# Projection weights of a streaming encoder layer: where they are loaded, where they are cast, and when zero rows are written

## The diff under test

w_u, w_v and w_qk were loaded by GpSimd's queue, which casts from float32 to bfloat16 on the way; now the sync engine's hardware queue loads them as float32 into space that lies free at that time, and VectorE casts them. The eight forget columns leave w_vf and come with the small inputs. The zero rows of qT and kT, two memsets of 64 x 16384 bfloat16 ahead of the first chunk, become two memsets of 64 x 8 x 256 float32 for each chunk of rows; the first pair stands after the last weight cast, and those of chunks 1 to 3 in step 2 of their chunk. The x tiles of chunk 1 are normed in later steps (squares in steps 3, 4, 6, 7 where they were in 0, 2, 4, 5), and bank 7 holds all their sums. The host packs w_qk as two halves.

```diff
-    w_u=(4, 128, 8, 256), w_qk=(128, 8, 1024), w_vf=(128, 8, 520),
+    w_u=(4, 128, 8, 256), w_qk=(2, 128, 4, 1024), w_v=(128, 8, 512),
...
-SMALL_A = dict(cT=(0, 40), b_adaT=(48, 48), n1gT=(96, 8), n2gT=(112, 8), bf_bc=(128, 8), ones=(144, 128))
+SMALL_A = dict(cT=(0, 40), b_adaT=(48, 48), n1gT=(96, 8), n2gT=(112, 8), bf_bc=(128, 8), ones=(144, 128), w_f=(272, 64))
...
+    z.at = 130560
+    w_qk32_1, kT32 = z((4, 1024), F32), arena[:, 130560 // 4:163328 // 4].rearrange("p (h t) -> p h t", h=NH)
+    z.at = 163328
...
+    z.at = 13312
+    w_v32, w_qk32_0 = z((8, 512), F32), z((4, 1024), F32)
+    qT32 = arena[:, 13312 // 4:46080 // 4].rearrange("p (h t) -> p h t", h=NH)
...
-    w_qk, w_vf = z((8, 1024), BF16), z((8, 520), BF16)
+    w_qk, w_v, w_f = z((8, 1024), BF16), z((8, 512), BF16), z((64,), BF16)
...
-    SQ_AT, SUM_AT, FIN_AT = (0, 2, 4, 5), (1, 3, 4, 5), (2, 4, 5, 6)
+    def steps_of(j):
+
+        return ((3, 4, 6, 7), (3, 5, 6, 7), (4, 6, 7, 7)) if j == 0 else ((0, 2, 4, 5), (1, 3, 4, 5), (2, 4, 5, 6))
...
+        for c in range(4):
+            e.wait_ge(*at("wa_cast", W_ORDER.index(c)))
+            e.dma_start(out=wa32[c], in_=I["w_u"][c]).then_inc(*sig(f"w_u{c}", by=16))
         e.dma_start(out=small_b, in_=I["small_b"]).then_inc(*sig("consts_2", by=16))
-        for t in range(4, 7):
+        e.wait_ge(*at("w_u_cast", 1))
+        e.dma_start(out=w_v32, in_=I["w_v"]).then_inc(*sig("w_v", by=16))
+        load_x(4)
+        e.wait_ge(*at("mod", 7))
+        e.wait_ge(*at("mod", 6))
+        e.dma_start(out=w_qk32_1, in_=I["w_qk"][1]).then_inc(*sig("w_qk1", by=16))
+        e.wait_ge(*at("w_u_cast", 3))
+        e.dma_start(out=w_qk32_0, in_=I["w_qk"][0]).then_inc(*sig("w_qk0", by=16))
+        for t in range(5, 7):
...
+            order = ((None, 7), (0, None), (1, 8), (2, None), (None, 9), (3, 10)) if j == 0 else (
+                (None, 4 * j + 7), (None, 4 * j + 8), (0, 4 * j + 9), (1, 4 * j + 10), (2, None), (3, None))
+            for c, t in order:
...
-        e.wait_ge(*at("wa6"))
-        for c in range(4):
-            e.dma_start(out=w_u[:, c], in_=I["w_u"][c]).then_inc(*sig(f"w_u{c}", by=16))
-        e.dma_start(out=w_vf, in_=I["w_vf"]).then_inc(*sig("w_vf", by=16))
-        e.wait_ge(*at("wa_cast", 7))
-        for hh in range(2):
-            e.dma_start(out=w_qk[:, 4 * hh:4 * hh + 4], in_=I["w_qk"][:, 4 * hh:4 * hh + 4]).then_inc(
-                *sig("w_qk", by=16))
...
+        e.tensor_copy(out=w_f, in_=w_f32).then_inc(*sig("w_f"))
...
+        def cast_u(c):
+            e.wait_ge(*at(f"w_u{c}"))
+            e.tensor_copy(out=w_u[:, c], in_=wa32[c]).then_inc(*sig("w_u_cast", c))
+
+        def zero_rows(j):
+
+            for heads in (qT32, kT32):
+                e.memset(heads[64:128, :, 256 * j:256 * j + 256], 0.0).then_inc(*sig("qk_pad", j))
+
+        cast_u(0)
+        cast_u(1)
...
-        e.wait_ge(*at("wa_cast", 7))
-        for heads in (qT, kT):
-            e.memset(heads[64:128], 0.0).then_inc(*sig("qk_pad"))
...
-            if i == 0:
-                e.wait_ge(*at("qk_pad"))
+            if i < 16 and i % 4 == 0:
+                e.wait_ge(*at("qk_pad", i // 4))
...
+                if j == 0 and s < 2:
+                    cast_u(2 + s)
+                elif j == 0 and s == 2:
+                    e.wait_ge(*at("w_v"))
+                    e.tensor_copy(out=w_v, in_=w_v32).then_inc(*sig("w_v_cast"))
+                elif j == 0 and s == 3:
+                    for hh, w32 in ((1, w_qk32_1), (0, w_qk32_0)):
+                        e.wait_ge(*at(f"w_qk{hh}"))
+                        e.tensor_copy(out=w_qk[:, 4 * hh:4 * hh + 4], in_=w32).then_inc(*sig("w_qk_cast", hh))
+                    for hh in range(2):
+                        e.wait_ge(*at("w_qk_cast", hh))
+                    e.wait_ge(*at("w_v_cast"))
+                    zero_rows(0)
+                elif 0 < j < 4 and s == 2:
+                    zero_rows(j)
...
-                e.wait_ge(*at(f"w_u{c}"))
+                e.wait_ge(*at("w_u_cast", c))
...
-                e.wait_ge(*at("w_qk"))
-                e.wait_ge(*at("w_vf"))
+                e.wait_ge(*at("w_qk_cast"))
+                e.wait_ge(*at("w_v_cast"))
...
-            if c == 0 and j < 4:
+            if c == 0 and 0 < j < 4:
...
-            if i % 4 == 0 and i < 12:
+            if i in (4, 8):
...
-                e.wait_ge(*at("w_vf"))
+                e.wait_ge(*at("w_f"))
```

More of the change, by code:

```diff
@@ L29 @@
     sconv=(128, 4, 4, 30), w_ada=(24, 128, 8, 256),
-    w_u=(4, 128, 8, 256), w_qk=(128, 8, 1024), w_vf=(128, 8, 520),
+    w_u=(4, 128, 8, 256), w_qk=(2, 128, 4, 1024), w_v=(128, 8, 512),
     w_out=(128, 8, 1024), w_gu=(11, 128, 2, 8, 256), w_down=(128, NF, 1024),
-    small_a=(128, 272), small_b=(128, 1648), small_c=(128, 416),
+    small_a=(128, 336), small_b=(128, 1648), small_c=(128, 416),
 )
-SMALL_A = dict(cT=(0, 40), b_adaT=(48, 48), n1gT=(96, 8), n2gT=(112, 8), bf_bc=(128, 8), ones=(144, 128))
+SMALL_A = dict(cT=(0, 40), b_adaT=(48, 48), n1gT=(96, 8), n2gT=(112, 8), bf_bc=(128, 8), ones=(144, 128), w_f=(272, 64))
 SMALL_B = dict(gqk=(0, 1024), triU=(1024, 128), triLs=(1152, 128), triUb=(1280, 64), masks=(1344, 128),
@@ L119, in emit @@
     z = Zone(0, 13312)
-    small_a, small_b, small_c = z((272,), F32), z((1648,), F32), z((416,), BF16)
-    cT, b_adaT, n1gT, n2gT, bf_bc, ones = (small_a[:, o:o + n] for o, n in SMALL_A.values())
+    small_a, small_b, small_c = z((336,), F32), z((1648,), F32), z((416,), BF16)
+    cT, b_adaT, n1gT, n2gT, bf_bc, ones, w_f32 = (small_a[:, o:o + n] for o, n in SMALL_A.values())
     gqk, triU, triLs, triUb, masks, conv_wG, conv_bT, ln_gT, ln_bT = (small_b[:, o:o + n] for o, n in SMALL_B.values())
@@ L126, in emit @@
     nln_g, nln_b = z((4,), F32), z((4,), F32)
-    eps_t, one_t = z((1,), F32), z((1,), F32)
+    eps_one = z((2,), F32)
+    eps_t, one_t = eps_one[:, 0:1], eps_one[:, 1:2]
     mod = z((6, 8, 5), F32)
@@ L283, in sum_bank @@
     def sum_bank(t):
-        return 6 + t % 2 if t < 4 else (4, 5, 7, 7)[t % 4]
+        return 6 + t % 2 if t < 4 else 7 if t < 8 else (4, 5, 7, 7)[t % 4]
     def bank_of(*event):
@@ L319, in sync_program @@
         for j in range(4):
-            for c, t in ((None, 4 * j + 7), (None, 4 * j + 8), (0, 4 * j + 9), (1, 4 * j + 10), (2, None), (3, None)):
+            order = ((None, 7), (0, None), (1, 8), (2, None), (None, 9), (3, 10)) if j == 0 else (
+                (None, 4 * j + 7), (None, 4 * j + 8), (0, 4 * j + 9), (1, 4 * j + 10), (2, None), (3, None))
+            for c, t in order:
                 if c is not None:
@@ L480, in gpsimd_program @@
                 for c, t in enumerate(nxt):
-                    if SQ_AT[c] == s:
+                    if steps_of(j)[0][c] == s:
                         tree(t, sqx, "xsq", "")
@@ L672, in scalar_program @@
                 for c, t in enumerate(nxt):
-                    if SQ_AT[c] == s:
+                    if steps_of(j)[0][c] == s:
                         square(t)
                 for c, t in enumerate(nxt):
-                    if FIN_AT[c] == s:
+                    if steps_of(j)[2][c] == s:
                         root(t, rstd[t % 2], sum_bank(t), "")
@@ L1187, in qkv @@
             for kc in range(8):
-                m = mm(bank(4)[0:R], hv[:, kc], w_vf[:, kc, 0:512], kc == 0, kc == 7)
+                m = mm(bank(4)[0:R], hv[:, kc], w_v[:, kc], kc == 0, kc == 7)
             m.then_inc(*sig("v_ps", i))
@@ L1219, in forget @@
                 for kc in range(8):
-                    m = mm(bank(7)[0:R, 8 * c:8 * c + 8], hT[j % 2][:, kc, 128 * c:128 * c + R], w_vf[:, kc, 512:520],
+                    m = mm(bank(7)[0:R, 8 * c:8 * c + 8], hT[j % 2][:, kc, 128 * c:128 * c + R], w_f[:, 8 * kc:8 * kc + 8],
                            kc == 0, kc == 7)
@@ L1244, in tensor_program @@
                 for c, t in enumerate(nxt):
-                    if SUM_AT[c] == s:
-                        norm_sum(t, sqx, sum_bank(t), "", *(("mod", 7) if j == 0 and c < 2 else ("vout", t - 5) if c == 0
+                    if steps_of(j)[1][c] == s:
+                        norm_sum(t, sqx, sum_bank(t), "", *(("aug_dve.cum", 0) if j == 0 and c == 0 else ("rstd_act.ln", t - 1) if j == 0
+                                                            else ("vout", t - 5) if c == 0
                                                             else ("qT", t - 6) if c == 1 else ("aug_dve.cum", j) if c == 2
@@ L1566 @@
         w_u=f(np.concatenate([ua, ug], 3).transpose(2, 0, 1, 3, 4).reshape(4, 128, 8, 256)),
-        w_qk=f(wi[:, :, 1024:2048]), w_vf=f(wi[:, :, 2048:2568]),
+        w_qk=f(wi[:, :, 1024:2048].reshape(128, 2, 4, 1024).transpose(1, 0, 2, 3)), w_v=f(wi[:, :, 2048:2560]),
         w_out=f(by_row(w_out[0])), w_gu=f(gu.transpose(3, 0, 1, 2, 4)), w_down=f(by_row(w_down[0])),
@@ L1582 @@
             sconv=f(state_conv[0, sb].transpose(2, 0, 1).reshape(4, 128, 4, 30).transpose(1, 0, 2, 3)),
```

(4 more changed lines are left out.)

## What the kernel has to compute

```python
def _mixer_inputs(x, shift, scale, norm1_g, w_in, b_f, q_norm_g, k_norm_g):
    h = _rmsnorm(x, norm1_g) * (1 + scale) + shift
    z = h @ w_in                       # 1024 -> 2 x 512 (u) + 3 x 512 (q, k, v) + 8 (f)
    u_a, u_g, q, k, v, f = jnp.split(z, ...)
    u = u_a * jax.nn.sigmoid(u_g)
    q = _rmsnorm(q.reshape(b, t, N_HEADS, HEAD_DIM), q_norm_g)
    k = _rmsnorm(k.reshape(b, t, N_HEADS, HEAD_DIM), k_norm_g)
    logf = jax.nn.log_sigmoid((f + b_f).astype(jnp.float32))
    return u, q, k, v, logf
```

## Baseline

| | us |
|---|---|
| median of 3 runs (1187.48 to 1190.08) | 1189.05 |
| the profiled execution | 1187.75 |
| its span, slowest core | 1186.2 |
| busy: TensorE matmul | 983.8 |
| busy: ScalarE | 442.0 |
| busy: VectorE | 429.5 |
| busy: GpSimd | 191.3 |

### One profiled run, no edit

The page is one execution under the profiler, slowest core; times in us unless marked ns, Lnnn a source line. Parts: engine busy times, 40 slices in busy tenths (PEclk is TensorE's granted clock), DMA queues, the critical chain, the costliest instruction groups (busy, mean ns, idle before and its releaser), DMA issues.

```text
span 1186.2 us, 20728 instructions; the slowest of 8 cores (1181.2 to 1186.2 us)
## 1 busy us (share of the span) xinstructions
PE 983.8 (83%) x7279; PEld 499.5 (42%) x7400; DVE 429.5 (36%) x786; ACT 442.0 (37%) x779; POOL 191.3 (16%) x278
## 2 busy tenths in 40 slices
PE   0137879798588687877689888999999999999998
PEld 0113434345344343433345564444444444444453
DVE  2685565654232424344425653112112212111111
ACT  2106666665345667575824553111111111100000
POOL 2304445424422222221100000000000000000000
PEclk9988989898699797988779999999999999999999
DMA  9951221101947574651297120196222110333311
GB/s 285 246 100 54 90 72 72 63 37 74 82 111 137 112 150 100 127 82 28 51 225 303 72 81 1 36 161 115 49 43 42 37 36 1 104 120 124 124 55 62
DMA packets 55253, 114.51 MB, mean 97 GB/s; under 512 B 20976, under 2 KB 29680, under 8 KB 51568
## 3 DMA queue, kind: packets, MB, share of 16 engines
q0 software_dynamic: 8208, 41.55, 20.3%
q1 hardware_dynamic: 46368, 67.43, 18.5%
q10 hardware_dynamic: 576, 4.19, 1.1%
HBM read 118.78 MB, written 26.33 MB: 122 GB/s over the span
## 4 chain that ended last, share of the span: by engine, by line
PE 59%; ACT 15%; DVE 11%; issue 9%; DMA 2%; POOL 1%; SPq 1%; ACTq 1%; DVEq 0%; POOLq 0%
PE ps L1128 58%; DVE arena L793 2%; DVE arena L829 2%; ACT arena L609 2%; DVE arena L917 2%; ACT arena L705 2%; ACT arena L645 1%; ACT arena L591 1%; ACT arena L738 1%; DMA arena<-xt 1%; ACT arena L741 1%; ACT arena L654 1%; SPq L360 1%; ACT arena L629 1%; DMA arena<-arena 1%
## 5 line engine op out<-in xcount | busy, mean ns | idle before, releaser
L1128 PE MATMUL ps<-arena 128*128 128x512 bf16 (+9 forms) x6943 | 963.3, 308 | 181.9 <-ACT arena L705 39.7
L1128 PEld LDWEIGHTS ps<-arena 128*128 128x128 bf16 (+3 forms) x7064 | 479.7, 105 | 658.6 <-issue 309.1
L705 ACT ACTIVATE arena<-ps 128x1024 bf16<-128x1024 f32 (+1 forms) x160 | 140.2, 893 | 95.5 <-PE ps L1128 94.5
L1101 DVE TENSOR_TENSOR arena<-ps,arena 128x512 bf16<-128x512 f32 (+1 forms) x110 | 63.6, 596 | 242.0 <-PE ps L1128 241.8
L766 ACT ACTIVATE arena<-ps 128x512 f32<-128x512 f32 (+1 forms) x110 | 57.4, 522 | 249.0 <-PE ps L1128 248.2
L1120 DVE SCALAR_TENSOR_TENSOR arena<-ps,arena 128x512 f32<-128x512 f32 x32 | 23.9, 750 | 127.7 <-PE ps L1128 117.4
L560 POOL DMA_DIRECT2D arena<-w_gu x11 | 5.8, 531 | 378.5 <-PE ps L1128 378.5
L609 ACT ACTIVATE arena<-arena 128x128 bf16<-128x128 f32 x112 | 46.1, 482 | 51.6 <-DVE arena L793 51.6
L793 DVE TENSOR_TENSOR arena<-arena 128x1024 f32<-128x1024 f32 (+1 forms) x34 | 44.3, 1304 | 46.9 <-ACT arena L602 46.9
L451 POOL TENSOR_TENSOR arena<-arena 128x512 f32<-128x512 f32 (+1 forms) x34 | 35.5, 1043 | 80.7 <-ACT arena L657 80.7
L418 POOL TENSOR_TENSOR arena<-arena 128x512 f32<-128x512 f32 (+1 forms) x17 | 24.2, 1422 | 92.8 <-ACT arena L591 92.8
(11 more groups left out here) (112 smaller groups left out, 498.6 us busy)
## 6 DMA issues: line engine op xcount, KB each, us to landing
arena<-xt SPq DMA_DIRECT2D x32, 512.0 KB, 17.7
arena<-w_gu POOLq DMA_DIRECT2D x11, 1024.0 KB, 8.3
arena<-arena SPq DMA_DIRECT2D x256, 33.8 KB, 3.5
arena<-w_ada POOLq DMA_DIRECT2D x16, 512.0 KB, 7.0
x_scratch<-arena SPq DMA_DIRECT2D x16, 512.0 KB, 4.6
arena<-x_scratch SPq DMA_DIRECT2D x16, 512.0 KB, 7.2
yp<-arena SPq DMA_DIRECT2D x32, 256.0 KB, 2.1
arena<-w_ada ACTq DMA_DIRECT2D x4, 1024.0 KB, 15.7
```

The source lines that it names most:

```text
L705: e.activation(out=PT[n % 3][:, 0:w], in_=bank(pair(n), 1024)[:, 0:w], func=AF.Exp).then_inc(*sig("pt", n))
L1101: e.tensor_tensor(out=hid[:, f, t0:t0 + n], in0=bank(bank_of("up", f, ci))[:, 0:n], in1=sil[k % 2][:, 0:n], op=ALU.mult).then_inc(*sig("hi ...
L1128: return e.matmul(out=out, lhsT=lhsT, rhs=rhs, start=start, stop=stop, skip_group_check=True)
```

## Expected

VectorE and the loads, not TensorE, were taken to bound the first 140 us. 20 us gained, less 5 (x tiles) and 10 (zero rows), gave 5 us, a little more with the clock: 1183 us, between 1172 and 1192.

## Measured

The edit hardly moved the run time (-0.33%).

The changed kernel takes 1184.82 us (median of 7 runs) beside 1187.84 us for the kernel before (7 runs); the ratio is 0.9967, with a 95% interval of 0.9955 to 0.9979. By the ratio it is faster by 0.33%, or 3.9 us; the two medians lie 3.0 us apart. The profiled execution took 1185.52 us; the spans of its cores lie between 1179.3 and 1184.0 us.

The account below looks back on a forecast made before the run.

Parts of the forecast that it names:

- The 3.4 us of idle time ahead of each old memset: Before chunk 0 on VectorE: idle read as part of each 13.71 us memset, 17.1 us for 16384 elements, 1.04 ns each.
- Chunk 0 was to open: Kernel head: opening at about 54 us, gated steps to 74, loads landed at 77, first head square near 88, 20 us earlier.
- The stretch from that square to chunk 1: First head square to chunk 1's first addition: 32.6 us with two x tiles; three now stand there, adding 5 us.
- The zero rows of chunks 1 to 3: Between third and fourth gate product, where ScalarE and VectorE wait for each other: 3.3 of each 4.3 us exposed, 10 in all.
- The sum 20 - 5 - 10 = 5: Whole kernel: 20 us earlier head square, less 5 for x tiles and 10 for zero rows, gives 5 us gained.
- The stages behind it: Later stages: untouched by the change, and starting earlier by the 5 us gained.
- A little more: TensorE's granted clock, low while it stood idle, may hold better and add a little to the 5 us; no size given.
- The strongest way to the other side: Hardware queue loads at half rate, chunk 1's last x tiles expose all latency: 15 us more, 1199 us; no separate chance given.
- 20 us for the loads and the memsets together: Kernel head: first head square near 88 us instead of 108.65, from early loads and shorter memsets, not priced apart.

## Review

### Why the prediction was right

The forecast was 1183 us and a gain of 5 us; measured were 1184.82 us and a gain of 3.9 us (ratio 0.9967). The main cause of the outcome: two memsets, 34 us of VectorE ahead of the first chunk, became eight that cost half as much in all, and only the first pair still stands ahead of chunk 0's first head square (the square of the k heads with which its q/k/v steps begin). With this part alone put into the old kernel it took 1181.33 us, 0.9942 of before (0.9927 to 0.9958), a gain of 6.9 us. The rest of the change together took 3 us of that back, and the later steps of the x tiles, with the order of loads and stores that goes with them, account for all of it: with both put back the changed kernel took 1180.61 us, 0.9931 of before (0.9915 to 0.9946), 4.2 us less than it had. The points of the forecast, one by one:

- The 3.4 us of idle time ahead of each old memset were read as part of it, 17.1 us for 16384 elements, and the new memsets of 2048 float32 elements were priced by the same 1.04 ns at 4.3 us a pair. Right: the new ones start 2.14 us apart, 1.045 ns per element. The Trainium skill says on its page "VectorE: DVE Perf Modes", section "Zero memsets can be issued as uint32 (trn2)", that a memset takes one cycle per element whatever the type; by that rule writing the same zero bytes as 4-byte elements halves the time, and the traces agree: 16384 bfloat16 elements held VectorE from 55.22 to 72.30, and the same bytes as float32 take 4 x 2.14 = 8.6 us.
- Chunk 0 was to open (its first bias addition) at about 54 us, its gate steps to end at 74, the weights to land at 77, the first head square to come near 88 instead of 108.65. Measured: 54.07, 76.0, 78.6 and 88.39. The agreement at 88 is in part luck, for the terms do not give it: 6.8 MB from 54.5 us at 340 GB/s land at 74.5 and not at 77, and with the cast (2.4), the memsets (4.3) and the scaling (3.4) behind them the square comes at 84.6. The load took longer than that because two more x tiles loaded beside the second half of w_qk, and the rate was lower: from 54.5 to 78.6 the DMA engines moved 7.46 MB at 310 GB/s.
- The stretch from that square to chunk 1 was to grow by 5 us, since three x tiles stood in it instead of two, two of them in the last step. It grew by 6.0 us, from 32.53 to 38.54. With the tiles put back into their old steps, and the order of loads and stores with them, it was 32.50 us, and attention opened 4.4 us earlier.
- The zero rows of chunks 1 to 3 were to expose 3.3 of each 4.3 us, 10 us in all. Right: with all zero rows moved ahead of the first q/k/v step these chunks were 10.0 us shorter, 3.3 us for a pair, while that step came 13.3 us later, and with the zero rows by chunk alone in the old kernel they were 9.9 us longer than before. In the changed kernel they grew by 11.1 us.
- The sum 20 - 5 - 10 = 5 is measured as 20.3 - 6.0 - 11.1 = 3.1 us on the slowest core where chunk 4 opens, and 3.8 us as a mean of all cores where attention opens. The stages behind it were forecast to take as long as before, and did within 1 us. Two terms of the sum came out short, each by about 1 us: the stretch with three x tiles (6.0 us, not 5), and the chunks 1 to 3, which grew by 1.1 us that the sum had no term for and that no run explains. The 1183 us are the 1189 us of before less 5 and a little more for the clock.
- A little more was allowed for in case TensorE's granted clock held better. It was 0.82 instead of 0.62 from 80 to 100 us, a mean of stretches at 2.4 and at 1.2 GHz, but 0.86 instead of 0.98 from 100 to 120 us, and no part of the gain was traced to the clock. That little more is not shown.
- The strongest way to the other side, half the load rate and late x tiles, did not come about: the DMA engines were 0.99 busy at 320 GB/s, and the square of tile 7, the last x tile of chunk 1, started without waiting. (Its 1199 us lay outside the stated range of 1172 to 1192.)

What the forecast did not say is what each part of the change is worth. It counted 20 us for the loads and the memsets together. The runs part them: zero rows by chunk alone, in the old kernel, bring the first head square from 108.65 to 91.79 us, 16.9 us of the 20.3. The new loads open chunk 0 12.0 us earlier but bring that square only 1.1 us further with the same tile steps. The four w_u casts (1.2 us each) and the three casts of w_v and w_qk (2.3 us each) now stand on VectorE, which is on the path; TensorE waited 6.0 us for the last of them in the changed kernel and 13.2 us with the old tile steps. And the first memset pair, which costs nothing while the old kernel waits for w_vf, now stands behind these casts (81.58 to 85.5 us in the changed kernel), and the square behind it. Whether the loads gain anything in the whole time is not resolved by these runs (0.9931 against 0.9942, intervals overlapping).

### What to carry to other kernels

- A gain at the head of a pipeline of engines that wait for each other is worth only what later stages leave of it: read every stage's opening in both traces, not only the first. Here 32 us at the first mark were 4 us where attention opened.
- Work taken off one place and spread over several others costs most of its length again at each place where engines wait for each other (here 3.3 of 4.3 us, three times), and nothing where its engine would have waited anyway (the first pair, while w_vf was landing). So shorten the work first (here: 4-byte elements) and then look for a wait that hides it. An estimate from these rows, which no run tested: all eight short memsets where the two long ones had stood would last 8 x 2.14 = 17.1 us, from 51.8 to 68.9 us; with short memsets chunk 0 of the old kernel opened at 66.19, once w_vf had landed, so this would cost 2.7 us there and spare the 9.9 us in chunks 1 to 3.
- When a change has several parts, price each at the mark where they meet. Taking casts off the loads and giving them to an engine on the path moved a wait of TensorE from a load to a cast, and the whole change gained 3.9 us where one part of it alone gained 6.9.

### What the runs showed of the hardware

- VectorE's record of a memset is shorter than the time it holds the engine: 13.71 us with 3.36 us of "issue" ahead for 16384 elements, 1.76 us with 0.38 us ahead for 2048. Counted from start to start it is 17.08 and 2.14 us, in both cases about 1.04 ns per element, in bfloat16 and in float32. The idle time ahead of a memset grows with its elements (3.36 and 0.38 us, about 0.2 ns each), which is why it is counted as part of it.
- By an estimate, the casting loads were not slower in what they read. From 60 to 80 us the kernel before shows 141 GB/s at a DMA share of 0.83, the changed one 320 GB/s at 0.99:

```profile
60.00:80.00 20.00, 10.26 (x63) 4.57 (x64) 16.64 (x2) 0.00 (x0) 0.00 (x0) 0.96 0.83 141
```

The bytes of all queues grew from 114.51 to 119.77 MB though HBM read 118.78 MB in both, and 5.26 MB is half of the float32 bytes of the moved weights, so a casting load seems to be counted by what it writes. The casting queue alone moved 2.64 MB in these 20 us and took 75.0% of the engines' time; counted double, that is 264 GB/s read at 0.75, or about 350 at a full share, beside 323 for the plain loads.
